# Exponentials of the stride-4 and stride-16 attention branches written in token order

### Which function is being tuned?

```python
DIL_CONFIGS = ((128, 1), (512, 4), (2048, 16))

def dilated_branch(q, k, v, window, dilation):
    qb, kb, vb = ...          # every dilation-th token forms a sub-sequence; blocks of 128 queries
    s = jnp.einsum('brhnqd,brhnkd->brhnqk', qb, kb).astype(jnp.float32) * scale
    s = jnp.where(valid, s, -jnp.inf)
    m = jnp.max(s, axis=-1, keepdims=True)
    p = jnp.exp(s - m)
    denom = jnp.sum(p, axis=-1)
    o = jnp.einsum('brhnqk,brhnkd->brhnqd', p.astype(v.dtype), vb).astype(jnp.float32) / denom[..., None]
    lse = m[..., 0] + jnp.log(denom)
    return o, lse             # back in token order

wts = jax.nn.softmax(jnp.stack(lses, axis=0), axis=0)
out = jnp.sum(wts[..., None] * jnp.stack(outs, axis=0), axis=0)
```

### Which lines change?

The exponentials of the steps d4, b4 and d16 are written in token order (index i, then r), the masks work on that layout in place, the denominators' matmuls read and write columns in a row, and the values' matmuls of these branches read their moving columns at the stride (4 or 16 elements) at which they write X.

```diff
@@ pe_values_dil
-                e.matmul(X[hs, cols], lhsT=V[:, par, v, hs], rhs=PT[:, slot, h, 128 * n:128 * n + 128],
+                e.matmul(X[hs, cols], lhsT=V[:, par, v, hs], rhs=PT[:, slot, h, slice(128 * n, 128 * n + 128) if d == 1 else cols],
                          start=st.kind == "d1" and n == 0, stop=False, skip_group_check=True)
         for h in range(2):
             hs = slice(64 * h, 64 * h + 64)
-            if st.kind in ("d1", "b1"):
-                out, rhs = Y[hs, 128 * n0:512], PT[:, slot, h, 0:st.width]
-            else:
-                out, rhs = Y[hs, :].rearrange("p (i r) -> p r i", r=4), PT[:, slot, h, :].rearrange("p (r i) -> p r i", r=4)
+            out, rhs = Y[hs, 128 * n0:512], PT[:, slot, h, 0:st.width]
             ins = e.matmul(out, lhsT=onesb[:], rhs=rhs, start=st.kind == "d1", stop=False, skip_group_check=True)
         if st.kind == "d1":
-            q = slice(32 * st.qt, 32 * st.qt + 32)
             for r in range(16):
                 for h in range(2):
                     hs = slice(64 * h, 64 * h + 64)
-                    e.matmul(X[hs, r:512:16], lhsT=V16[:, par, r, hs], rhs=PT16[:, h, 128 * r + q.start:128 * r + q.stop],
+                    e.matmul(X[hs, r:512:16], lhsT=V16[:, par, r, hs], rhs=PT16[:, h, 512 * st.qt + r:512 * st.qt + 512:16],
                              start=False, stop=False, skip_group_check=True)
             for h in range(2):
                 hs = slice(64 * h, 64 * h + 64)
-                ins = e.matmul(Y[hs, :].rearrange("p (i r) -> p r i", r=16), lhsT=onesb[:],
-                               rhs=PT16[:, h, :].rearrange("p (r i) -> p r i", r=16)[:, :, q],
-                               start=False, stop=False, skip_group_check=True)
+                ins = e.matmul(Y[hs, :], lhsT=onesb[:], rhs=PT16[:, h, 512 * st.qt:512 * st.qt + 512], start=False, stop=False, skip_group_check=True)
@@ act_exp
         if st.kind == "d16":
-            out = PT16[:, :, 512 * st.qt:512 * (st.qt + 1)]
+            out = PT16.rearrange("p h (i r) -> p h r i", r=16)[:, :, 4 * st.qt:4 * st.qt + 4, :]
...
             out = PT[:, g % 4, :, 0:st.width]
+            if st.kind in ("d4", "b4"):
+                out = PT[:, g % 4].rearrange("p h (i r) -> p h r i", r=4)
...
-        e.activation(out=out, in_=pall[:, 2 * kp:2 * kp + 2, 0:st.width], func=AF.Exp, scale=0.125).then_inc(act_e, 1)
+        src = pall[:, 2 * kp:2 * kp + 2, 0:st.width]
+        if st.kind in ("d4", "b4", "d16"):
+            src = src.rearrange("p h (r i) -> p h r i", r=4)
+        e.activation(out=out, in_=src, func=AF.Exp, scale=0.125).then_inc(act_e, 1)
@@ dve_mask
         if st.kind == "d16":
-            v = PT16[:, :, 512 * st.qt:512 * (st.qt + 1)]
-        else:
-            v = PT[:, (s * NS + i) % 4, :, 0:128 * nb]
-        v = v.rearrange("p h (n q) -> p h n q", q=128)
+            v = PT16.rearrange("p h (i r) -> p h r i", r=16)[:, :, 4 * st.qt:4 * st.qt + 4, :]
+        elif st.kind in ("d4", "b4"):
+            v = PT[:, (s * NS + i) % 4].rearrange("p h (i r) -> p h r i", r=4)
+        else:
+            v = PT[:, (s * NS + i) % 4, :, 0:128 * nb].rearrange("p h (n q) -> p h n q", q=128)
```

### Where does the old version spend its time?

One profiled execution on the slowest core, in us unless ns is written; L12 is line 12 of the kernel. 1 busy time (PEld: TensorE's weight loads), 2 busy tenths in 40 slices (PEclk: granted clock), 3 DMA queues, 4 the chain that ended last, 5 costly groups with the idle time before them and its releaser, 6 DMA issues.

```text
span 3102.2 us, 54521 instructions; the slowest of 8 cores (3080.2 to 3102.2 us)
## 1 busy us (share of the span) xinstructions
PE 2862.3 (92%) x19216; PEld 1433.0 (46%) x19216; DVE 1263.5 (41%) x2315; ACT 1114.3 (36%) x1776; POOL 365.5 (12%) x396
## 2 busy tenths in 40 slices
PE   4899999898998999999758999998989989999997
PEld 2344444555555444444324444445555554444443
DVE  2443335344343533333324433353444445433323
ACT  3111115576665511111540111155766655111116
POOL 0111110011100011110411111100111010111104
PEclk8899999999998999999878999999999999999999
DMA  7443342212324333332623333412123242333322
GB/s 156 45 41 41 39 44 35 39 22 35 53 60 86 52 38 42 41 41 35 169 86 45 41 41 38 45 30 44 22 34 54 59 100 31 41 39 42 41 35 109
DMA packets 294467, 162.09 MB, mean 52 GB/s; under 512 B 257984, under 2 KB 262208, under 8 KB 294208
## 3 DMA queue, kind: packets, MB, share of 16 engines
q0 software_dynamic: 247936, 86.00, 26.0%
q1 hardware_dynamic: 46272, 72.61, 7.6%
HBM read 206.80 MB, written 25.17 MB: 75 GB/s over the span
## 4 chain that ended last, share of the span: by engine, by line
PE 82%; DVE 5%; ACT 5%; issue 4%; DMA 3%; POOL 0%; DVEq 0%; ACTq 0%; SPq 0%; POOLq 0%
PE pall L562 20%; PE pall L568 19%; PE pall L583 18%; PE pall L631 7%; PE pall L769 4%; PE pall L690 3%; PE pall L636 3%; PE pall L662 2%; PE pall L668 2%; DMA U<-ffn_up 1%; PE pall L718 1%; PE pall L541 1%; DVE hb L980 1%; ACT junk L815 1%; ACT U L889 1%
## 5 line engine op out<-in xcount | busy, mean ns | idle before, releaser
L866 ACT ACTIVATE U<-pall 128x512 f32<-128x512 f32 x352 | 209.8, 597 | 1480.9 <-PE pall L562 1480.8
L562 PE MATMUL pall<-hT,U 128*128 128x512 bf16 x2816 | 682.8, 386 | 28.2 <-ACT U L866 15.1
L568 PE MATMUL pall<-hT,U 128*128 128x512 bf16 x2816 | 671.8, 382 | 11.6 <-DMA U<-ffn_up 11.6
L1005 DVE TENSOR_TENSOR U<-U,pall 128x512 bf16<-128x512 f32 x352 | 241.9, 688 | 1024.4 <-PE pall L568 965.9
L583 PE MATMUL pall<-U 128*128 128x512 bf16 x2816 | 622.6, 382 | 0.0
L996 DVE SCALAR_TENSOR_TENSOR x_sb<-pall,x_sb 128x512 f32<-128x512 f32 x640 | 441.4, 691 | 154.4 <-PE pall L583 81.0
L889 ACT ACTIVATE U<-pall 128x1024 bf16<-128x1024 f32 (+1 forms) x472 | 422.9, 933 | 152.4 <-PE pall L668 83.4
L562 PEld LDWEIGHTS pall<-hT,U 128*128 128x128 bf16 x2816 | 278.1, 99 | 371.3 <-issue 49.7
L568 PEld LDWEIGHTS pall<-hT,U 128*128 128x128 bf16 x2816 | 277.4, 99 | 351.8 <-issue 25.8
L583 PEld LDWEIGHTS pall<-U 128*128 128x128 bf16 x2816 | 276.1, 98 | 330.5 <-issue 8.9
L1101 DVE TENSOR_TENSOR U<-U,maskb 128x1024 bf16<-128x1024 bf16 (+1 forms) x280 | 143.7, 517 | 287.8 <-ACT U L889 287.0
(11 more groups left out here) (80 smaller groups left out, 1730.4 us busy)
## 6 DMA issues: line engine op xcount, KB each, us to landing
U<-ffn_gate POOLq DMA_DIRECT2D x88, 256.0 KB, 5.5
U<-ffn_up POOLq DMA_DIRECT2D x88, 256.0 KB, 6.6
U<-ffn_down POOLq DMA_DIRECT2D x88, 256.0 KB, 6.7
x_sb<-x SPq DMA_DIRECT2D x32, 512.0 KB, 11.2
y<-U SPq DMA_DIRECT2D x32, 512.0 KB, 2.7
U<-w_in POOLq DMA_DIRECT2D x48, 256.0 KB, 7.9
U<-U SPq DMA_DIRECT2D x128, 64.0 KB, 2.0
x_sb<-v_turn SPq DMA_DIRECT2D x16, 512.0 KB, 5.3
```

The source lines that it names most:

```text
L562: ins = e.matmul(pb[k], lhsT=wg_r[:, c % 3, dc, :], rhs=hT[:, dc, ts], start=dc == 0, stop=dc == 7)
L568: ins = e.matmul(pb[2 + k], lhsT=wu_r[:, c % 3, dc, :], rhs=hT[:, dc, ts], start=dc == 0, stop=dc == 7)
L866: e.activation(out=sg[:, k, :], in_=pb[k], func=AF.Silu).then_inc(act_silu, 1)
L1005: e.tensor_tensor(out=aT[:, c % 8, tq * 512:(tq + 1) * 512], in0=sg[:, k, :], in1=pb[2 + k], op=ALU.mult).then_inc(dve_aT, 1)
```

### What were the times without the change?

| | |
|---|---|
| time, median of 3 runs | 3280.15 us (3098.83 to 3432.07) |
| profiled execution, its own time | 3103.77 us |
| its span | 3102.2 us |
| PE, DVE, ACT, POOL busy | 92%, 41%, 36%, 12% |
| chain of work that ended last | PE 82%, DVE 5%, ACT 5%, issue 4%, DMA 3% |
| dilated units of the two sequences | about 835 to 985 us and 2413 to 2553 us |

### Faster or slower?

The edit cost 3.7% of the run time.

The changed kernel takes 3219.65 us (median of 5 runs, 3218.26 to 3221.63), 1.0373 times the kernel before (95% interval 1.0335 to 1.0412): slower by some 115 us. In some executions of these kernels the cores of one die, or of both, run at a lower TensorE clock and take longer (the median of 3280.15 us of the kernel before is one of them); the times and ratios here leave such executions out, except that, where four cores are named, they are those of a die that kept the usual clock. The forecast was 3101 us, between 3080 and 3125.

The account below looks back on a forecast made before the run. The prediction took TensorE to set the pace in the dilated units and summed -20 + 14 + 1 + 3, about -2 us on 3103.77 us, to 3101 us, between 3080 and 3125.

Parts of the forecast that it names:

- TensorE is busy nearly without a gap in the dilated units: Dilated units: TensorE sets the pace, while exponentials and masks run beside it, with values three steps behind.
- some 290 us: Part of the span that the prediction gave to the dilated units, where the change acts.
- denominators' matmuls in a row give back 20 us of TensorE: Denominators of d4, b4 and d1 steps: 56 x 0.23 + 32 x 0.22 = 20 us saved, almost all on the path.
- the values' matmuls of the stride-16 branch take 14 us more: Stride-16 values: strided reads need 61 ns a pair against 33, +0.45 us a tile over 32 tiles, +14 us.
- those of the stride-4 branch nothing: Stride-4 values: strided reads should hide behind the strided output's 0.63 us, +0 to 2 us, summed as +1.
- the sum: TensorE's terms in the forecast: -20 us for denominators, +14 for stride-16 values, +1 for stride-4 values.
- ScalarE would slow "little": Exponentials of 1.02 us, writing strided blocks: little slowing, within the 3 us put for exponentials and masks.
- the masks to 1.2 us: Masks on strided blocks: from 0.69 to about 1.2 us each, within the 3 us put for both engines.
- both engines had slack of some microseconds a step: ScalarE's exponentials and the masks: both have slack of some microseconds a step, so only 3 us was put.
- doubled exponentials that set the pace where no projections are put in: Slow-side case: strided writes double exponentials to 2 us, ScalarE sets the pace, 3170 us; slower by over 2% had chance 0.05.

### Why was the prediction wrong?

The main cause: in the changed kernel ScalarE's exponentials of the stride-4 and stride-16 branches write bf16 with a jump in SBUF at every element. One of 1024 elements takes 2.5 us with jumps of 4 elements and 4.8 us with jumps of 16, against 1.02 us in a row, and in the dilated units ScalarE then sets the pace in TensorE's stead. With the exponentials alone strided, and VectorE's mask products in a row, the kernel took 3214.02 us (one execution) of the changed kernel's 3219.65; with the 32 exponentials of the d16 steps (those that compute the stride-16 branch) alone strided it took 1.0218 times the kernel before. With every element in the same place, but exponentials and masks walking their blocks in the order of memory, it took 3098.36 and 3099.47 us, no more than the kernel before.

Point by point (a "filled" step lies in a unit with projections put in, the "last" unit has none; steps are measured from one exponential's start to the next one's):

- That TensorE is busy nearly without a gap in the dilated units: true where projections are put in (18.1 to 19.5 of every 20 us from 835 to 955 us in the trace of the kernel before), not in the last unit (15.0 of the 20 us from 975 on). Nor are these units the "some 290 us" of the span that the prediction took, but 374, from the first to the last exponential of each sequence's.
- That denominators' matmuls in a row give back 20 us of TensorE: right. With TensorE's part of the change alone (exponentials and masks as before) their groups fell by 21 us.
- That the values' matmuls of the stride-16 branch take 14 us more, as their moving columns are read 16 elements apart, and those of the stride-4 branch nothing: right, 14.1 us more and 1.0 us less. TensorE's part alone made the kernel 0.9985 times the one before (0.9971 to 0.9999), 4.7 us; the sum said 5, and that the two agree so closely is in part luck.
- That ScalarE would slow "little" when it writes with a stride, and the masks to 1.2 us, 3 us together: this is the step that failed. It was mis-sized by some 120 us (3219.65 against 3099.7 us with TensorE's part alone). Exponentials went to 2.5 and 4.8 us, the masks to 2.5 and 4.8 us as well. No row of the kernel before had an exponential or mask with jumps in SBUF, so the 3 us rested on nothing measured; yet the scores' matmuls in the trace of the kernel before, from which the prediction had worked out 0.92 ns a column for TensorE's reads of SBUF at stride 4 and 1.9 at stride 16, against 0.45 in a row, were used for TensorE alone and not as a warning for the two other engines.
- That both engines had slack of some microseconds a step: not ScalarE, even with the old durations. A d16 step is 3.2 us where projections are put in and 1.9 us where not; less an exponential of 1.02 us and, in the first, a cast of 0.59, that leaves 1.6 and 0.9 us, and 0.4 us in the step of the stride-1 branch's previous blocks in the last unit (1.36 us with an exponential of 0.97). An exponential of 4.8 us and a cast of 0.6 us fill 5.4 us. In the changed kernel a filled d16 step took 5.18 us and one of the last unit 4.60.
- The way in which the prediction saw the time end on the slow side, doubled exponentials that set the pace where no projections are put in (3170 us; slower by over 2% had a chance of 0.05), was the right mechanism, too small: it doubled what went up by 2.4 and 4.7 times, and it looked at the stretches without projections, while the filled d16 steps lost 12 x 1.94 of the 34 us that the d16 steps of a sequence lost.
- The masks: with them alone strided the kernel lost 1.62%. They cost when ScalarE is fast: four d16 masks of 4.7 us then queue up, and in the last unit TensorE waits 12 us for them. With the exponentials slow already, they add little: 3214 us with masks in a row, 3219.65 with both strided, though TensorE's values still wait 16.3 + 8.4 = 25 us for masks there. The two losses, 3.5% and 1.6%, don't add up to the 3.7% of both; a likely reason, not tried, is that exponentials 4.6 to 5.2 us apart let masks of 4.8 us nearly keep up.
- TensorE's clock: between 835 and 1055 us the changed kernel was granted as little as 0.50 in one stretch of 20 us (after the stretch and its length comes TensorE's busy us; the last but two is the clock), while TensorE waited for ScalarE and, at its end, for masks:

```profile
995.00:1015.00 20.00, 13.90 (x204) 8.63 (x202) 15.19 (x12) 18.60 (x12) 2.28 (x5) 0.91 0.88 186
1015.00:1035.00 20.00, 4.75 (x54) 2.59 (x52) 19.52 (x8) 17.95 (x9) 0.00 (x0) 0.50 0.42 115
```

0.50 is the lower of its two levels, 1.2 of 2.4 GHz. The kernel before had 0.74 in its last unit, from 975 to 995 us, where TensorE was busy for 15.0 of 20 us, and 1.00 from 835 to 955. TensorE's busy time was 2891.6 us, against 2851.7 with its part of the change alone, and a projection's matmul of 512 columns took 410 ns in the mean, against 385. That the waits bring the lower clock fits both traces; how much of the loss it bears was not tried.

A page of the Trainium skill bears on this: "SBUF — State Buffer", section "Door 1: The DMA port swizzle", has 16-byte lines in SBUF, full speed from two accesses to a line on, and so free strides up to 8 bf16 elements. By that rule the stride-4 exponential, two elements to a line, would have stayed at 1.02 us. It took 2.47 us, so the measurement differs from the rule there; that stride 16 costs more agrees in direction (4.8 us).

### What carries over to other kernels?

An element's place and the order in which an instruction visits the places are two choices: when a layout is moved from one engine to another, let each writer walk its output in the order of memory, and take the jumps on the PSUM side of ScalarE, where they cost nothing here. Written so, the change neither costs nor gains anything that these runs show. When a change makes a hitherto contiguous access strided on another engine, price that access by a measured row of some strided access of that memory; "there is slack" has to be checked against the slowest kind of step, not the mean. An engine 36% busy over the kernel was enough to lose 114 us, as soon as its instruction was longer than the step.

### What did the runs show of the hardware?

- bf16 writes to SBUF with a jump at every element: 2.4 ns an element at 4 elements apart and 4.7 ns at 16 on ScalarE, and the same on VectorE for a product in place (2.47 and 4.81 us for 1024), though in a row ScalarE takes 1.0 and VectorE 0.67 ns. Runs of 4 elements, 16 apart, cost ScalarE nothing (1.025 us).
- ScalarE's read of f32 from PSUM with a jump of 128 columns at each element: no cost (1.024 us for 1024).
- A mask product whose mask operand repeats each element four times, with data in the order of memory, took 1.22 us against 0.69. The masks of the d4 steps, whose data lie in a row, took as long as those of the d16 steps, whose data jump at every fourth element. So the data's jumps are not what does it; both share the repeated operand, which was not tried alone.
- TensorE: a matmul that reads its moving columns 4 apart and writes PSUM 4 apart took no longer than one that only writes so (35.6 and 36.6 us the group of 448).
